# A hybrid attention layer: reordered opening, transposes ahead of the residual, last span split

## What was changed

Four things. In the opening every tile now has one order: Q and K interleaved by row of the contraction, a V group, "S", a V group, "B", two V groups; the second half of hT goes ahead of the additions in all tiles; and ScalarE copies the spread factor out of PSUM one tile later (step "rb"). At the output projection one residual load is issued ahead of the transposes instead of four, and the second and third groups change places. The last span of 256 tokens becomes two of 128, and two finishing multiplications are put behind each group in both.

```diff
--- before.py
+++ after.py
@@ -25,7 +25,8 @@
 LAG = 2
 THIRDS = [(0, 15), (15, 30), (30, 44)]
 
-SPANS = [(t, 0, GT) for _ in range(2) for t in range(4)] + [(0, 0, GT), (1, 0, GT), (2, 0, GT), (3, 0, 256), (3, 256, GT)]
+SPANS = [(t, 0, GT) for _ in range(2) for t in range(4)] + [(0, 0, GT), (1, 0, GT), (2, 0, GT),
+                                                           (3, 0, 256), (3, 256, 384), (3, 384, GT)]
 NSPAN = len(SPANS)
 
 
@@ -358,8 +359,6 @@
         self.rest = kept
         self.run_jobs([(nu - 1, 2)], 12)
         self.flush()
-        for d in range(XAHEAD):
-            self.step("xa", d)
         self.outproj_a(nu)
         self.outproj_b()
         self.ffn(0)
@@ -380,43 +379,40 @@
                     for r in grp.pieces:
                         self.final[r] = id(grp)
             self.step("x", tg, 0)
+            if tg:
+                self.step("rb", tg - 1)
             for n in waiting[:2]:
                 self.step("ev", n)
             self.step("x", tg, 1)
             for n in waiting[2:]:
                 self.step("ev", n)
-            if tg == 0:
-                waiting = [self.begin(gq), self.begin(gk)]
-                for i in range(NK):
-                    for n in waiting:
-                        self.step("mm", n, i, i + 1)
-                waiting.append(self.whole(gv[0], False))
-                self.step("S", tg, self.bank())
-                waiting.append(self.whole(gv[1], False))
-                self.step("B", tg, self.bank())
-                waiting += [self.whole(x, False) for x in gv[2:]]
-            elif tg == 1:
-                waiting = [self.whole(gq, False)]
-                self.step("S", tg, self.bank())
-                waiting.append(self.whole(gk, False))
-                self.step("B", tg, self.bank())
-                waiting += [self.whole(x, False) for x in gv]
-            else:
-                self.step("S", tg, self.bank())
-                waiting = [self.whole(gq, False)]
-                self.step("B", tg, self.bank())
-                waiting += [self.whole(x, False) for x in [gk] + gv]
+            waiting = [self.begin(gq), self.begin(gk)]
+            for i in range(NK):
+                for n in waiting:
+                    self.step("mm", n, i, i + 1)
+            for n in waiting:
+                self.release(n)
+            waiting.append(self.whole(gv[0], False))
+            self.step("S", tg, self.bank())
+            waiting.append(self.whole(gv[1], False))
+            self.step("B", tg, self.bank())
+            waiting += [self.whole(x, False) for x in gv[2:]]
+        self.step("rb", 3)
         for n in waiting:
             self.step("ev", n)
 
     def outproj_a(self, nu):
 
+        self.step("xa", 0)
         while self.due:
             self.later()
+        for d in range(1, XAHEAD):
+            self.step("xa", d)
         groups = []
         for d in range(NK):
             r = self.piece("wo", d)
             groups += [Dense("o", d, tg, [r], sid=4 + tg) for tg in range(2)]
+        groups[1], groups[2] = groups[2], groups[1]
         for grp in groups:
             for r in grp.pieces:
                 self.final[r] = id(grp)
@@ -544,7 +540,7 @@
                     fo += [(sid - 1, x) for x in range(NK)]
                 if fo:
                     self.step("fo", *fo.pop(0))
-                if fo and sid == 12:
+                if fo and sid >= 12:
                     self.step("fo", *fo.pop(0))
             self.sums_out()
         for f in fo:
@@ -703,7 +699,7 @@
     for j, (n, g, a, b) in enumerate(jobs):
         if UNITS[n][0] == "d":
             diff_seq[j] = len(diff_seq) + 1
-    ac_done = [15, 30, 45, 60, 90, 90, 120, 120, 150, 150, 165, 180, 195]
+    ac_done = [15, 30, 45, 60, 90, 90, 120, 120, 150, 150, 165, 180, 195, 210]
     n_sum = {"q": s_qke, "k": s_qke, "v": s_vev, "o": s_x2, "d": s_x2, "g": s_sil, "u": s_glu}
     seq = {"q": 0, "v": 0, "o": 0, "g": 0, "u": 0}
     qk_ready, v_ready, x2_at = {}, {}, {}
@@ -920,6 +916,7 @@
 
     def act_program():
         st = {"ring": 0}
+        b_at = {}
 
         def exps(i):
             it = items[i]
@@ -970,6 +967,19 @@
                 ACT.activation(out=sg[:, (grp.seq - 1) % 2, :], in_=ps[:, grp.bank, :],
                                func=AF.Silu).then_inc(s_sil, 1)
 
+        def rstd_out(sid):
+            ACT.wait_ge(s_B, sid + 1)
+            if sid in (4, 5):
+                ACT.wait_ge(s_qke, 104)
+            elif sid in (6, 7):
+                ACT.wait_ge(s_h2, 32)
+            elif sid in (8, 9):
+                ACT.wait_ge(s_h2, 64)
+            elif sid >= 10:
+                ACT.wait_ge(s_fo, 32)
+            ACT.activation(out=rbc_of(sid), in_=ps[:, b_at[sid], 0:SPANS[sid][2] - SPANS[sid][1]],
+                           func=AF.Copy).then_inc(s_rb, 1)
+
         def constants():
             ACT.wait_ge(s_set_dve, 4)
             ACT.activation(out=lsm[:, 2:4], in_=lsm[:, 0:2], func=AF.Exp).then_inc(s_set_act, 1)
@@ -996,18 +1006,12 @@
                 ACT.wait_ge(s_x2, x2_at[sid, d])
                 square(sid, d, XS[:, (2 * d + tg - 2) % 8, :] if sid in (6, 7) else tile_of(tg, d, c0, c1))
             elif s[0] == "B":
-                sid, b = s[1:]
-                ACT.wait_ge(s_B, sid + 1)
-                if sid in (4, 5):
-                    ACT.wait_ge(s_qke, 104)
-                elif sid in (6, 7):
-                    ACT.wait_ge(s_h2, 32)
-                elif sid in (8, 9):
-                    ACT.wait_ge(s_h2, 64)
-                elif sid >= 10:
-                    ACT.wait_ge(s_fo, 32)
-                ACT.activation(out=rbc_of(sid), in_=ps[:, b, 0:SPANS[sid][2] - SPANS[sid][1]],
-                               func=AF.Copy).then_inc(s_rb, 1)
+                b_at[s[1]] = s[2]
+                if s[1] >= 4:
+                    rstd_out(s[1])
+            elif s[0] == "rb":
+                rstd_out(s[1])
+
 
 
     def dve_program():
@@ -1037,10 +1041,10 @@
                                   scalar1=nw[:, 0, k:k + 1], scalar2=None, op0=ALU.mult).then_inc(s_hT, 1)
                 st["sq"] += 1
                 sq_at[tg, k] = st["sq"]
-                if k >= 2 and (tg or k < 8):
+                if 2 <= k < 8:
                     add_square(tg, k - 1)
             if half:
-                for k in range(NK - 1 if tg else 7, NK):
+                for k in range(7, NK):
                     add_square(tg, k)
 
         def empty(n):
```

## The program it belongs to

```python
def rmsnorm(x, w):
    y = x * lax.rsqrt(jnp.mean(x * x, axis=-1, keepdims=True) + RMS_EPS)
    return y * w

h = rmsnorm(x, attn_norm_w)                       # x: 2048 tokens x 2048
proj = h @ w_in                                   # q, k, v of two head groups
oa = diff_attention(qa, ka, va, ...)              # 8 heads, two 64-wide softmax maps each, ALiBi, causal
ob = swa_sink_attention(qs, ksw, vs, sinks)       # 16 heads, window 128, 4 kv heads
x = x + concat([oa, ob]) @ w_out
h = rmsnorm(x, ffn_norm_w)
x = x + (silu(h @ w_gate) * (h @ w_up)) @ w_down  # 2048 -> 5632 -> 2048
return rmsnorm(x, final_norm_w)
```

## Baseline

| | |
|---|---|
| time, median of 3 runs | 2915.83 us (2915.55 to 2915.83) |
| profiled execution, its own time | 2919.17 us |
| its span, slowest core (core 6) | 2918.1 us |
| TensorE busy | 2834.6 us, 97% of the span |
| VectorE, ScalarE, GpSimd busy | 867.9, 647.5, 239.9 us |
| sixteen 512-column matmuls, undisturbed (119.25 us) | 3.62 us |
| granted clock, 30 to 60, 60 to 90, 90 to 120 us | 0.89, 0.85, 0.92 |
| granted clock, 120 us to the end of the matmuls | 1.00 in the stretches asked for |

### Its profile

How to read it: one execution, slowest core, us unless ns; L and a number is a source line. 1 busy time by engine, 2 the same in 40 slices (tenths; PEclk the granted TensorE clock), 3 DMA queues, 4 the chain that set the end, 5 groups by cost and what they waited for, 6 DMA issues and landing times.

```text
span 2918.1 us, 43262 instructions; the slowest of 8 cores (2907.0 to 2918.1 us)
## 1 busy us (share of the span) xinstructions
PE 2834.6 (97%) x16332; PEld 1405.1 (48%) x16332; DVE 867.9 (30%) x1943; ACT 647.5 (22%) x1158; POOL 239.9 (8%) x420
## 2 busy tenths in 40 slices
PE   5999999999979999999999999999999999999998
PEld 3655565544634444444444444444444444444446
DVE  5454434455434532212011210142302111110126
ACT  4477665543521110000000000021000000000012
POOL 1000000000000110000000000001000000001110
PEclk9999999999989999999999999999999999999999
DMA  9211111233156776544444444446984444445543
GB/s 258 57 25 32 31 30 30 35 53 51 35 120 149 176 183 149 106 76 80 76 74 75 77 79 80 72 77 111 176 170 75 79 80 73 75 78 96 92 72 116
DMA packets 133018, 261.01 MB, mean 89 GB/s; under 512 B 50256, under 2 KB 58576, under 8 KB 132816
## 3 DMA queue, kind: packets, MB, share of 16 engines
q0 software_dynamic: 51264, 174.09, 36.0%
q1 hardware_dynamic: 81552, 84.16, 9.6%
HBM read 398.69 MB, written 25.17 MB: 145 GB/s over the span
## 4 chain that ended last, share of the span: by engine, by line
PE 90%; SPq 4%; DVE 2%; DMA 2%; issue 1%; ACT 1%; POOL 0%; DVEq 0%; ACTq 0%; POOLq 0%
PE ps L823 79%; PE ps L816 4%; SPq L1379 4%; PE ps L875 3%; PE ps L846 3%; DMA stage<-xT 1%; DMA OB<-obf 1%; DVE acc_in L1029 1%; ACT pT L933 0%; PE ps L887 0%; PE ps L896 0%; DMA wr<-wv 0%; DVE ost L1117 0%; DVE X L1176 0%; DVE pT L1091 0%
## 5 line engine op out<-in xcount | busy, mean ns | idle before, releaser
L823 PE MATMUL ps<-OB,wr 128*128 128x512 bf16 x6656 | 1442.9, 379 | 15.6 <-DMA OB<-obf 14.7
L823 PEld LDWEIGHTS ps<-OB,wr 128*128 128x128 bf16 x6656 | 651.3, 98 | 798.8 <-issue 19.4
L823 PE MATMUL ps<-act,wr 128*128 128x512 bf16 x2368 | 511.9, 379 | 0.0
L823 PE MATMUL ps<-hT,wr 128*128 128x512 bf16 x1664 | 459.6, 388 | 23.0 <-DVE hT L1036 17.0
L970 ACT ACTIVATE sg<-ps 128x512 f32<-128x512 f32 x176 | 105.1, 597 | 1509.4 <-PE ps L823 1509.4
L933 ACT ACTIVATE pT<-ps,bias 128x512 bf16<-128x512 f32 (+3 forms) x662 | 377.2, 629 | 271.7 <-PE ps L846 266.8
L1065 DVE TENSOR_TENSOR act<-sg,ps 128x512 bf16<-128x512 f32 x176 | 120.9, 687 | 1042.5 <-PE ps L823 1042.5
L823 PEld LDWEIGHTS ps<-act,wr 128*128 128x128 bf16 x2368 | 231.7, 98 | 279.4
L1081 DVE TENSOR_TENSOR X<-ps,X 128x512 f32<-128x512 f32 (+1 forms) x240 | 157.4, 656 | 500.7 <-PE ps L823 493.9
L823 PEld LDWEIGHTS ps<-hT,wr 128*128 128x128 bf16 x1664 | 147.8, 99 | 181.5 <-issue 72.6
L816 PE MATMUL ps<-wr,hT 128*128 128x256 bf16 x1152 | 144.1, 274 | 6.2 <-DMA wr<-wv 6.2
(11 more groups left out here) (84 smaller groups left out, 966.6 us busy)
## 6 DMA issues: line engine op xcount, KB each, us to landing
wr<-wg POOLq DMA_DIRECT2D x88, 512.0 KB, 6.2
wr<-wu POOLq DMA_DIRECT2D x88, 512.0 KB, 6.2
wr<-wd POOLq DMA_DIRECT2D x64, 480.0 KB, 5.9
stage<-xT SPq DMA_DIRECT2D x16, 1024.0 KB, 15.5
wr<-wo POOLq DMA_DIRECT2D x32, 512.0 KB, 7.4
wr<-wi POOLq DMA_DIRECT2D x26, 512.0 KB, 6.7
out<-X SPq DMA_DIRECT2D x48, 256.0 KB, 7.8
X<-xT SPq DMA_DIRECT2D x16, 512.0 KB, 13.7
```

The costliest lines, as they stand in the source:

```text
L823: ins = PE.matmul(out=ps[:, grp.bank, c0:c1], lhsT=w[:, i * 128:(i + 1) * 128] if grp.pieces else kept(grp.a, i), rhs=rhs[:, i, c + c0:c + ...
```

## Expected

TensorE was taken to bound the kernel nearly everywhere. Savings of 12 us in the opening and 8 at the output projection, less 4 lost in the tail, made 16: 2915.8 becomes 2900; predicted 2901 us, range 2893 to 2909.

## On the chip

New time over old: 0.9937, so faster.

The changed kernel takes 2897.72 us (median; 2897.54 to 2897.74), the kernel before 2915.69 us: ratio 0.9937, 95% interval 0.9923 to 0.9951. The profiled execution took 2897.54 us, its slowest core, core 3, 2896.5 us.

A forecast was written before the change was run, and what follows sets the result against it.

The forecast's parts named there:

- only TensorE's waits and its slowed groups can pay: Whole kernel: TensorE bounds it nearly everywhere, so only stretches in which it waits or runs slowed can pay.
- Opening: Start of the kernel, between 50 and 137 us: the new order removes most TensorE waits and slowed groups; 12 us saved.
- the 17 us that TensorE loses there: Opening, between 50 and 137 us: TensorE's waits and slowed groups together, about 17 us that can be recovered.
- the wait for the PSUM bank: Opening, tile 1's first V group: waits for tile 0's bank, emptied after the squares; 3 us, 2 more at lower clock.
- Transposes: Output projection: with one load ahead and another group to run meanwhile, the 14.74 us wait shrinks to about 2; 8 saved.
- The 4 us that a later X load was to give back: Output projection: the second group's eviction needs an X load issued after the transposes, which gives back some 4 us.
- Tail: Last 256 columns, made two spans of 128: a shorter exposed end but a later last addition; 4 us lost.
- The exposed end: Tail: with finishing multiplications at 128 columns instead of 256, the exposed end shrinks by 3 to 4 us.
- the 7 us: Tail: VectorE filled for about 32 us against 25 of matmuls, so the last addition comes about 7 us later.

## Review

### Why the prediction was right

The kernel went from 2915.7 to 2897.7 us, 18 us or 0.6% faster; forecast were 2901, from a sum that gave 16 us less. The main cause is the opening: the first scores start 13.0 us earlier (122.97 against 135.94 us, medians of the cores), and with the opening alone put back they started at 137.3 us and the kernel took 2912 us. The second is the order of the transposes, 9.2 us. The split of the last span costs 3.4.

- **That only TensorE's waits and its slowed groups can pay** was right. Its work has not shrunk; it waits less, and the granted clock between 60 and 90 us rose from 0.85 to 0.94.
- **Opening, 12 us forecast, 13.0 measured.** The forecast put the 17 us that TensorE loses there down to two things: the sums of squares stand ahead of Q, and in tile 1 the additions, alternating with hT, pace Q. Both are true of the kernel before (a wait of 3.73 us ahead of the sums in tile 2, and on its slowest core six of some 0.6 us in Q of tile 1). The forecast took the change as one and did not see that TensorE's order removes both, and that hT ahead then costs more than it gives. TensorE's new order alone, with the additions alternating with hT as before and the spread factor copied later, brought the scores to 121.1 us, 1.9 us earlier than the whole change: with Q and K interleaved each row of hT feeds two matmuls, so that the pacing costs two waits of 0.4 us, and the V group ahead of the sums covers the last additions. hT ahead with the old order brought them only to 131.1 us: the waits in tiles 2 and 3, where the sums stood ahead of Q, were gone, but in tile 1, where they stood right behind Q, TensorE waited 6.59 us. On top of the new order, hT ahead brings the wait for the PSUM bank that was forecast at 3 us and 2 more for the clock. That measured 2.34 us on five cores, with 1.7 more for the 32 matmuls behind it (5.32 against 3.65 us), and came in tile 1 alone. The 13 us are the order's gain less what hT ahead takes back.
- **Transposes, 8 us forecast, 9.2 measured, by two errors that nearly cancel.** The wait was to shrink from 14.7 to 2 us; on the eight cores it went from 11.1 to 14.7 down to 2.1 to 5.7, so that this term was put too well. The 4 us that a later X load was to give back did not come: on core 3 VectorE began the eviction of the second group at 820.68 us, when the load landed, and TensorE, which needed that bank only after another group, did not wait for it; one core of the eight waited 0.46 us. That the total came so near is luck. With four loads ahead of the transposes and the old order of groups, on cores 0 to 3 the waits were 11.5 to 15.2 us again and the kernel took 2908.7 us. The Trainium skill, "DMA: Bandwidth & Descriptors", section "Queues, rings and completion order", says that each DMA engine takes the descriptors of a ring in their order; the later landing behind four loads agrees.
- **Tail, 4 us lost as forecast, 3.4 measured, in part by luck.** The exposed end is 2.6 us shorter (forecast 3 to 4), but the last sums come 6.9 us later after those of the span before (forecast 7), and 0.9 us are gained ahead of these. With the last span whole again the kernel took 2894.2 us. The forecast put the 7 us down to VectorE alone, 32 us of work against 25 of matmuls; added up from its instructions' durations (0.28 us at 128 columns, 0.40 at 256) that work is about 28 us, an estimate. With its additions and finishing multiplications in these spans cut to one column each, the stretch fell from 31.1 to 27.4 us and the time to 2893.7: that is 3.7 us of the 6.9. The other 3.2 come with more matmuls in the stretch (24.1 us of them instead of 21.7) and one more round of sums and spread, which the forecast did not count.
- **Attention, for which nothing was forecast,** is 1.0 us shorter in the median of the cores. Two cores of the kernel before took 685.1 and 686.2 us there where the others took 681.4 to 683.0, and two of the changed kernel 683.8 and 684.1 where the others took 680.6 to 681.2; no run was made for this, and it stays open.

### What to carry to other kernels

Give an engine that must wait for a reduction something to do between the work that feeds the reduction and the reduction itself: an order of TensorE that does so brought the first scores here from 135.9 to 121.1 us. Speeding up the feeder in the old order brought them to 131.1, and on top of the new order it only moved the wait to a buffer that another engine frees late (123.0). On a queue that carries both, issue the transfer that the bottleneck engine waits for ahead of those that are merely early. A tail is split only as far as every engine beside the matmuls keeps up: here fourteen matmuls of 128 columns take 0.79 us (0.057 each), and VectorE, with four instructions to do beside half of the groups, came round once in 1.19 us in the first of the two spans.

### What the runs showed of the hardware that was not expected

In the changed kernel five cores wait 2.34 or 2.35 us for the bank in tile 1, and their next V group takes 5.32 us; the other three wait 1.38, 2.17 and 2.18 us, and theirs takes 3.65 us, the full clock's time. The granted clock of that group was 0.67 on core 3 (waited 2.34) and 1.00 on core 1 (waited 2.17). A difference of less than 0.2 us in the wait goes with 1.67 us behind it, so a wait's price is not in proportion to its length here. The wait for the same four transposes falls into two groups over the cores, 11.1 to 11.3 us on four cores and 14.4 to 14.7 on the other four before the change, with both kinds on each die; the change lowers both, and why they differ was not tried.
